# Prompt attention of a hybrid decoder trunk: five PSUM banks shared between the scores and the first pass, split 2 + 3 or 3 + 2

## The chip, the cores and the metric

One core of one Trainium2 chip. The metric is the device time of one execution in microseconds; a kernel is run several times and the median counts. Engines: TensorE (PE, matmuls; PEld is its weight load), VectorE (DVE), ScalarE (ACT), GpSimd (POOL) and the sync engine's DMA queue (SP). Line numbers (L1217) are those of the kernel.

## The reference, cut to what matters

The program is one inference step of a decoder layer. An RMSNorm and one input projection feed three groups (attention with forget gates, a state-space group, attention over a memory), for a prompt of 4096 tokens and for 8 single new tokens; an output projection, a residual and a last RMSNorm follow. The change lies in the prompt attention, of 6 heads of 64:

```python
def fox_attend(q, c_q, q_pos, k, v, c_k):
    s = jnp.einsum('bqhd,bkhd->bhqk', q, k).astype(jnp.float32) * (HEAD_DIM ** -0.5)
    s = s + jnp.swapaxes(c_q, 1, 2)[..., :, None] - jnp.swapaxes(c_k, 1, 2)[..., None, :]
    causal = jnp.arange(k.shape[1])[None, :] <= q_pos[:, None]
    s = jnp.where(causal, s, -jnp.inf)
    p = jax.nn.softmax(s, axis=-1)
    return jnp.einsum('bhqk,bkhd->bqhd', p.astype(v.dtype), v)
```

Here c is the running sum of the log forget values of a head.

## The kernel before, in words

The program runs in stages, one after another: projection of the prompt, forget gates, prompt attention (`fox_prompt`, L733 to L1275), memory attention, the state-space group, the new tokens' attention, output. Each of the eight PSUM banks holds 128 x 512 fp32 values.

**Two passes.** The prompt attention subtracts from each query's scores a maximum that is found ahead. So each head has a first pass and a main pass. The first pass (`first_pass`, L1148) computes rough scores, 128 queries by up to 512 keys at a time, with one matmul (L1158), and on the diagonal a small mask matmul (L1161). VectorE takes each chunk's maximum (L993) and, when a block of 512 queries is through, the negated maximum over chunks (L997). A transpose (L1146), a copy (L1002) and a small DMA (L863) turn it into a row that the main pass adds. A head has 144 such chunks (`pre`, `NPR`).

**The main pass.** A step (b, r) covers the 512 queries of block b and the 512 keys of group r, r up to b: 36 steps a head, in the order (0,0), (1,0), (1,1), (2,0) and so on, numbered 0 to 35; step (5,4) is 19, (6,2) is 23, (3,2) is 8, (7,0) is 28. A step has four score chunks of 128 keys by 512 queries, each of two matmuls (L1217 of the high parts, L1218 of the low parts and the offsets), and on the diagonal, where chunks get shorter, a mask matmul (L1220). ScalarE takes the exponential of a chunk (L1103) into one of 8 buffers. After the scores of step s TensorE computes the sums of step s-1: the products with the values (L1179) and with ones (L1189).

**How they are woven.** The first pass of a block runs well ahead, between the score chunks of other blocks. `COUNTS` and `NEXT` (L767, L768) say how many first-pass chunks a step has: 5 in most, 6 in step 3, 4 in steps 12, 17, 18, 23 to 25 and 30 to 32, 2 in step 35, none in steps 0 and 26 to 29. Steps 30 to 35 do those of the next head, so the last head has none there. With five, each of the first three score chunks is followed by one and the fourth by two (`cut`, L1211). The order of work on each engine is fixed by the program.

**The shared banks.** Five banks serve these two streams: score chunk n writes bank `n % SB`, first-pass chunk n writes bank `XB + n % NPRE`. TensorE may write a bank again when it has been read. These two waits are (L1216 and L1155):

```python
pe.wait_ge(ex, at(NMN, h, n - SB + 1))
pe.wait_ge(pre_max, at(NPR, h + 1, n - NPRE + 1))
```

The first waits for the exponential of chunk n - SB, the second for the maximum of chunk n - NPRE. The other three banks hold transposes, folds and rows (`TB`), the value sums (`OB`) and the ones-sums (`DB`).

**What else VectorE and ScalarE do there.** When a block's sums are complete, ScalarE copies both banks out (L1090, L1091) in the steps of `COPY`, after its second exponential of that step. TensorE folds them at the end of the step (L1199). In the step after, one of `FINISH` (2, 3, 5, 8, 12, 17, 23, 30), VectorE first takes a reciprocal of the folded bank (L1006) and a product (L1008), then the first maximum of the step, then the gating (L1015), then the other maxima. It also splits queries and keys into high and low parts (L974 to L977, L966 to L968). In the lead-in, ahead of the first step of the first head, the first pass of blocks 0 to 2 (24 chunks) runs by itself. Heads 2 to 5 are a loop on the engines; the first and the last are written out. Below, heads are counted from 1.

Of the kernel before, what the change touches and what calls it, by code (L numbers as in the profile page):

```python
# [732 lines left out]
def fox_prompt(nc, c, k_out, v_out, ssm_c, a):  # L733
# [5 lines left out]
    NG = NT // KG  # L739
    LASTB = NB - 1  # L740
    QS = 4
    SB, XB, NPRE, TB, OB, DB = 2, 2, 3, 5, 6, 7
    PS = 2 * KG
    HQ = 256
    k_h = k_out.rearrange("l o (t p) h d -> (l o h) p t d", p=P)
# [1692 lines left out]
def build(nc, a, o):  # L2438
# [16 lines left out]
    with ExitStack() as s:  # L2455
        def sb(name, shape, dt=F32):
            return s.enter_context(nc.sbuf_tensor(name, shape, dt))

        c.ident, c.identb = sb("ident", [P, P]), sb("identb", [P, P], BF16)
        c.upper, c.lower_strict = sb("upper", [P, P]), sb("lower_strict", [P, P])  # L2460
        c.mask_kq, c.mask_qk = sb("mask_kq", [P, P], BF16), sb("mask_qk", [P, P], BF16)
        c.ones = sb("ones", [P, P])
        c.minus_half = sb("minus_half", [P, 8])
        c.flogit = sb("flogit", [P, T // P, NF])
        c.negc = sb("negc", [P, NF, T // P])
        c.lfs = sb("lf_sample", [8, NF])
        c.mix_s = sb("mix_s", [P, KD, 8])
        c.bank = [s.enter_context(nc.psum_tensor(f"bank{i}", [P, 512], F32)) for i in range(8)]
        setup_constants(nc, c)
        with nc.cleanup_on_exit(), ExitStack() as s2:  # L2470
            ssm_c = SsmConstants(nc, s2)
            project_prompt(nc, c, a["x_prompt"], a["w_in"], a["g_norm"], o["k_prompt"], o["v_prompt"], ssm_c, a)
            forget_gates(nc, c, a["b_f"], o["logf_prompt"])
            fox_prompt(nc, c, o["k_prompt"], o["v_prompt"], ssm_c, a)
        memory_prompt(nc, c, a["mem_prompt"], a["g_mem"], a["w_mem_kv"], o["memk_prompt"], o["memv_prompt"],
                      lambda block: sample_project(nc, c, a, o, block))
        with nc.cleanup_on_exit(), ExitStack() as s2:
            past = Past(nc, s2, a)
            ssm(nc, c, a, o["ssm_prompt"], o["ssm_sample"], past)
            sample_attend(nc, c, a, past)  # L2480
        mix_out(nc, c, a, o["y_prompt"], o["y_sample"])
# [28 lines left out]
```

## Time and profile before

| | us |
|---|---|
| median of 3 runs | 3719.88 |
| lowest and highest | 3709.61, 3720.45 |
| the profiled execution, its own time | 3704.73 |
| its span, first to last instruction | 3703.0 |
| TensorE busy | 3288.9 |
| VectorE busy | 1744.0 |
| ScalarE busy | 975.6 |
| mean granted clock of TensorE, share of 2.4 GHz | 0.932 |

The profile is of one execution. Busy time of TensorE counts matmuls whose ends are modelled and overlap the next one's start, so it overstates; the distance between the starts of two matmuls tells more. A wait is shown in brackets, as the idle time ahead of an instruction and what ended it. Some waits show only at PEld, where the next weight load is held back while the matmul ahead still runs.

### The profile page before, as it was taken

Reading aid. Unit: us, or ns where it says so; the run is one execution under the profiler, and the core shown is the slowest. Engines: PE = TensorE matmul, PEld = TensorE weight load, DVE = VectorE, ACT = ScalarE, POOL = GpSimd, SP = SyncE. Lnnn points to the kernel's source line nnn. Section 1 sums busy time; section 2 is a strip of 40 time slices with the busy share of each in tenths; the row PEclk is TensorE's granted clock in tenths of the full one; section 3 lists DMA queues with packets and bytes.
Section 4 is the critical chain, followed back from the end, with each engine's and each line's share of the span. In section 5 each row is a group of like instructions: output and inputs, shape, how many; then the busy total and the mean of one; then the engine's idle time right before and its main releaser. Section 6 shows DMA issues by size and latency. Waiting matters only on the chain. (4 is left out here: it accounts for less than half of the span.)

```text
span 3703.0 us, 46030 instructions
## 1 busy us (share of the span) xinstructions
PE 3288.9 (89%) x15560; PEld 2102.3 (57%) x15560; DVE 1744.0 (47%) x2642; ACT 975.6 (26%) x1834; POOL 649.6 (18%) x1272
## 2 busy tenths in 40 slices
PE   7999999999959999999999999996767980479998
PEld 6888888888834444444444444442433540257776
DVE  5434443443235556566465564642763770443342
ACT  2111111111104443444444444342320110021220
POOL 0000000000036777720000000000003665000000
PEclk9999999999968999999999999998778885689999
DMA  5444553454342121120110101003116862334432
GB/s 174 162 134 160 172 160 121 166 165 137 120 68 72 52 75 54 55 73 18 39 25 21 39 18 28 17 4 134 68 46 192 265 198 84 103 120 139 133 116 74
DMA packets 325010, 370.28 MB, mean 100 GB/s; under 512 B 153524, under 2 KB 254556, under 8 KB 324772
## 3 DMA queue, kind: packets, MB, share of 16 engines
q1 hardware_dynamic: 240164, 243.75, 22.4%
q10 hardware_dynamic: 72720, 74.77, 6.2%
q0 software_dynamic: 11904, 48.87, 3.8%
q8 instruction: 131, 2.15, 0.2%
q14 instruction: 91, 0.75, 0.1%
HBM read 267.60 MB, written 99.61 MB: 99 GB/s over the span
## 5 line engine op out<-in xcount | busy, mean ns | idle before, releaser
L1103 ACT ACTIVATE p<-bank,ncol 128x512 f32<-128x512 f32 (+1 forms) x864 | 549.6, 655 | 793.5 <-PE bank L1218 595.5
L993 DVE TENSOR_REDUCE pm<-bank 128x1 f32<-128x512 f32 (+2 forms) x864 | 532.1, 643 | 338.0 <-PE bank L1158 292.4
L1179 PE MATMUL bank<-p,v_tok 128*64 128x512 f32 (+2 forms) x1728 | 412.1, 583 | 0.3 <-issue 0.3
L579 PE MATMUL bank<-xhi,whi 128*128 128x512 f32 x1024 | 410.0, 400 | 2.3 <-DVE xlo L519 1.7
L579 PE MATMUL bank<-xhi,wlo 128*128 128x512 f32 x1024 | 404.7, 395 | 0.0
L579 PE MATMUL bank<-xlo,whi 128*128 128x512 f32 x1024 | 403.3, 394 | 0.0
L1217 PE MATMUL bank<-qhi,kst 128*128 128x512 f32 (+1 forms) x864 | 381.1, 441 | 19.9 <-ACT p L1103 12.9
L1158 PE MATMUL bank<-kone,qone 66*128 66x512 f32 (+2 forms) x864 | 333.1, 408 | 27.3 <-DVE pm L993 15.8
L1218 PE MATMUL bank<-qlo,kone 66*128 66x512 f32 (+1 forms) x864 | 330.3, 382 | 0.0
L1217 PEld LDWEIGHTS bank<-qhi,kst 128*128 128x128 f32 x864 | 163.4, 189 | 250.6 <-issue 151.6
L498 DVE CAST whi<-wraw 128x3072 fp32r<-128x3072 f32 (+2 forms) x64 | 104.3, 1630 | 354.7 <-PE bank L579 354.7
L1189 PE MATMUL bank<-p,ones 128*32 128x512 f32 (+1 forms) x1728 | 234.7, 573 | 0.0
L579 PEld LDWEIGHTS bank<-xhi,wlo 128*128 128x128 f32 x1024 | 192.8, 188 | 45.5
L579 PEld LDWEIGHTS bank<-xhi,whi 128*128 128x128 f32 x1024 | 193.0, 188 | 44.8 <-issue 3.6
L579 PEld LDWEIGHTS bank<-xlo,whi 128*128 128x128 f32 x1024 | 193.6, 189 | 42.8
L1179 PEld LDWEIGHTS bank<-p,v_tok 128*64 128x64 f32 x1728 | 118.5, 138 | 171.0 <-issue 113.3
L1158 PEld LDWEIGHTS bank<-kone,qone 66*128 66x128 f32 x864 | 167.5, 196 | 80.6 <-DVE pm L993 41.9
L2412 PE MATMUL bank<-wo_hi,mx_hi 128*128 128x512 f32 x512 | 205.8, 402 | 0.8 <-DVE wo_raw L2332 0.8
L2412 PE MATMUL bank<-wo_hi,mx_lo 128*128 128x512 f32 x512 | 203.2, 397 | 0.0
L2412 PE MATMUL bank<-wo_lo,mx_hi 128*128 128x512 f32 x512 | 203.0, 396 | 0.0
L500 DVE TENSOR_TENSOR wlo<-wraw,whi 128x3072 fp32r<-128x3072 f32 (+2 forms) x64 | 198.3, 3099 | 2.2
L632 ACT ACTIVATE fstage<-bank 128x512 f32<-128x512 f32 x104 | 62.4, 600 | 455.8 <-PE bank L579 455.8
(397 smaller groups left out, 4531.9 us busy)
## 6 DMA issues: line engine op xcount, KB each, us to landing
wraw<-in_w_in SPq DMA_DIRECT2D x40, 1536.0 KB, 6.7
ssm_consts<-gp POOLq DMA_DIRECT2D x6, 3080.0 KB, 10.4
x_tok<-in_x_prompt SPq DMA_DIRECT2D x32, 512.0 KB, 5.6
wraw<-in_w_in SPq DMA_DIRECT2D x16, 1024.0 KB, 5.8
gate_t<-fstage ACTq DMA_DIRECT2D x64, 256.0 KB, 2.2
mx_x<-in_x_prompt SPq DMA_DIRECT2D x32, 512.0 KB, 3.3
out_y_prompt<-mx_xo ACTq DMA_DIRECT2D x32, 512.0 KB, 2.8
wraw<-in_w_in SPq DMA_DIRECT2D x8, 1560.0 KB, 8.3
```

Of the source, the lines that this page charges most:

```text
L498: dve.tensor_copy(hi, raw).then_inc(whi_done, 1)
L500: dve.tensor_tensor(wlo[:, slot, :, 0:w], raw, hi.bitcast(F32), ALU.subtract).then_inc(wlo_done, 1)
L579: mm = pe.matmul(dst, lhsT, rhs, start=(k == 0 and ws is whi and xs is xhi), stop=(k == KD - 1 and ws is wlo))
L632: act.activation(out, bank[:], ACT.Silu if scale is None else ACT.Copy, scale=1.0 if scale is None else scale).then_inc(evac_done, 1)
L993: dve.tensor_reduce(pm[:, b % 2, r, ch:ch + 1], c.bank[XB + n % NPRE][:, 0:w], AX.X, ALU.max).then_inc(pre_max, 1)
L1103: act.activation(p[:, n % PS, q0:512], c.bank[n % SB][:, q0:512], ACT.Exp, bias=ncol[:, KG * r + i:KG * r + i + 1]).then_inc(ex, 1)
L1158: mm = pe.matmul(bank[:, 0:w], qone[:, b % QS, q], kone[:, 512 * ch:512 * ch + w], start=True, stop=True)
L1179: pe.matmul(c.bank[OB][rows, q0:512], v[:, KG * r + i, :], p[:, (n0 + i) % PS, q0:512], start=(r == 0 and q0 == 0), stop=(r == b and i >= ...
L1189: pe.matmul(c.bank[DB][32 * i:32 * (i + 1), q0:512], c.ones[:, 0:32], p[:, (n0 + i) % PS, q0:512], start=(r == 0 and q0 == 0), stop=(r == ...
L1217: pe.matmul(bank[:, q0:512], kst[:, j * P:(j + 1) * P], qhi[:, b % QS, q0:512], start=True, stop=False)
L1218: mm = pe.matmul(bank[:, q0:512], kone[:, j * P:(j + 1) * P], qlo[:, b % QS, q0:512], start=False, stop=True)
L2412: mm = pe.matmul(c.bank[4 + 2 * (t % 2) + h][:], ms_[:, j, k, t * P:(t + 1) * P], ws_[:, k, 512 * h:512 * (h + 1)], start=(k == 0 and ws_ ...
```

## The change

One line of `fox_prompt`:

```diff
@@ -739,7 +739,7 @@
     NG = NT // KG
     LASTB = NB - 1
     QS = 4
-    SB, XB, NPRE, TB, OB, DB = 2, 2, 3, 5, 6, 7
+    SB, XB, NPRE, TB, OB, DB = 3, 3, 2, 5, 6, 7
     PS = 2 * KG
     HQ = 256
```

The scores get banks 0 to 2 in place of 0 and 1, the first pass banks 3 and 4 in place of 2 to 4. Score chunk n waits for the exponential of chunk n-3 in place of n-2, first-pass chunk n for the maximum of chunk n-2 in place of n-3. Instructions, their order and their sizes stay.

## Rows read from the trace of the kernel before

**Rows 1.** The page, busy us (share of the span), instructions.
```profile
PE 3288.9 (89%) x15560; PEld 2102.3 (57%) x15560; DVE 1744.0 (47%) x2642; ACT 975.6 (26%) x1834; POOL 649.6 (18%) x1272
```

**Rows 2.** The loop's stretch: length, busy us of PE, PEld, DVE, ACT, POOL, clock, DMA.
```profile
1120.66:2538.00 1417.34, 1381.37 (x7025) 647.03 (x7025) 763.51 (x1293) 612.95 (x999) 362.48 (x810) 0.99 0.13 37
```

**Rows 3.** Waits of TensorE's matmuls in that stretch: total us, times, longest.
```profile
PE bank L1158 <- DVE pm L993: 15.8, 35, 1.4
PE bank L1217 <- ACT p L1103: 12.9, 36, 1.3
```

**Rows 4.** Waits of TensorE's weight loads in the same stretch.
```profile
PEld bank L1217 <- ACT p L1103: 82.5, 273, 1.5
...
PEld bank L1158 <- DVE pm L993: 39.7, 72, 1.8
```

**Rows 5.** Order of time in step (5,4), head 3: start us, us, engine; TensorE, VectorE, ScalarE.
```profile
1723.22 0.40 PE L1158 MATMUL bank<-kone,qone 66*128 66x512 f32 x1
...
1724.16 0.51 PE L1217 MATMUL bank<-qhi,kst 128*128 128x512 f32 x1
1724.50 0.40 PE L1218 MATMUL bank<-qlo,kone 66*128 66x512 f32 x1
1724.74 0.39 PE L1158 MATMUL bank<-kone,qone 66*128 66x512 f32 x1
...
1725.43 0.62 PE L1158 MATMUL bank<-kone,qone 66*128 66x512 f32 x2
...
1726.09 1.94 PE L1179 MATMUL bank<-p,v_tok 128*64 128x512 f32 x8
...
1723.65 3.50 DVE L993 TENSOR_REDUCE pm<-bank 128x1 f32<-128x512 f32 x5 [1.44 <-PE bank L1158]
...
1723.42 2.90 ACT L1103 ACTIVATE p<-bank,ncol 128x512 f32<-128x512 f32 x4 [3.14 <-PE bank L1218]
```

**Rows 6.** All maxima and all exponentials: duration in ns, min/median/max, starts, forms.
```profile
L993 DVE TENSOR_REDUCE pm<-bank x864: 280/691/694, 1086.7 to 2475.4; 128x1 f32<-128x512 f32 x142, 128x1 f32<-128x128 f32 x12, 128x1 f32<-128x384 f32 x11, 128x1 f32<-128x256 f32 x8
...
L1103 ACT ACTIVATE p<-bank,ncol x864: 367/688/719, 1123.4 to 2532.8; 128x512 f32<-128x512 f32 x147, 128x256 f32<-128x256 f32 x10, 128x384 f32<-128x384 f32 x8, 128x128 f32<-128x128 f32 x8
```

**Rows 7.** Order of time in step (7,0), head 3, which has no first-pass chunk: TensorE.
```profile
1778.17 0.39 PE L1218 MATMUL bank<-qlo,kone 66*128 66x512 f32 x1
1778.88 0.51 PE L1217 MATMUL bank<-qhi,kst 128*128 128x512 f32 x1 [0.32 <-ACT p L1103]
```

**Rows 8.** Order of time in step (7,1), head 4: TensorE, then ScalarE.
```profile
2021.73 1.94 PE L1179 MATMUL bank<-p,v_tok 128*64 128x512 f32 x8
...
2020.94 0.61 ACT L1091 ACTIVATE d_parts<-bank 128x512 f32<-128x512 f32 x1
```

**Rows 9.** Order of time in step (6,2), head 3, a finishing step: TensorE, then VectorE.
```profile
1750.05 0.39 PE L1158 MATMUL bank<-kone,qone 66*128 66x512 f32 x1
...
1750.94 0.44 PE L1158 MATMUL bank<-kone,qone 66*128 66x384 f32 x1
...
1748.07 1.76 DVE L1006 RECIPROCAL rec<-bank 128x256 f32<-128x256 f32 x1 [2.83 <-PE bank L1199]
...
1750.20 0.68 DVE L993 TENSOR_REDUCE pm<-bank 128x1 f32<-128x512 f32 x1
...
1751.13 1.75 DVE L993 TENSOR_REDUCE pm<-bank 128x1 f32<-128x512 f32 x3
```

**Rows 10.** Order of time in step (3,2), head 3, a finishing step with five chunks.
```profile
1656.30 0.50 PE L1158 MATMUL bank<-kone,qone 66*128 66x512 f32 x1 [0.44 <-DVE pm L993]
```

**Rows 11.** Order of time in the lead-in, first pass of block 2: VectorE, then PEld.
```profile
1102.15 6.71 DVE L993 TENSOR_REDUCE pm<-bank 128x1 f32<-128x512 f32 x12 [0.91 <-PE bank L1158]
...
1101.31 0.93 PEld L1158 LDWEIGHTS bank<-kone,qone 66*128 66x128 f32 x3 [1.63 <-DVE qlo L977]
```

**Rows 12.** A stretch of step (1,1), head 3, by busy time; then TensorE in it.
```profile
1611.65:1615.07 3.42, 3.36 (x9) 1.06 (x9) 2.94 (x7) 0.00 (x0) 0.00 (x0) 0.50 0.02 4
...
1612.43 3.23 PE L1179 MATMUL bank<-p,v_tok 128*64 128x512 f32 x8
```

## The prediction

> **What bounds the kernel now.** I read the page first, then the split by stretches, the waits, and last the order of time inside single steps. The page says that TensorE is busy for most of the span [rows 1]. The stretches put the prompt attention's loop at 1120.66 to 2538.00 us: TensorE is busy 1381 of 1417 us, VectorE 764, ScalarE 613 [rows 2]. TensorE sets the pace there, so each pause on it counts in full, and time on the other two counts only where TensorE waits for it. The change touches two such waits. A score chunk (L1217, L1218) waits for the exponential of the chunk that had its bank; a first-pass chunk (L1158) waits for the maximum of the chunk that had its own. TensorE idles 12.9 us for the first and 15.8 us for the second [rows 3]. That understates both, since a late weight load also costs: loads of L1217 were held back 273 times, loads of L1158 72 times [rows 4].
>
> **How one wait is priced.** In step (5,4) of the third head, matmuls of 512 columns start 0.23 us apart when their weights are loaded ahead: first-pass chunk 1 at 1723.22, the third score chunk at 1724.16. Exponential 0 ended about 1724.11 (start 1723.42 plus 0.69 us, the median), the third score chunk's load was held until then, and its second matmul came at 1724.50, 0.34 us later in place of 0.23 [rows 5, 6]. So a release reaches TensorE about 0.05 us after the releaser's end, and a load that could not run ahead costs 0.10 us more.
>
> **Part one, scores from two banks to three.** Score n then waits for exponential n-3. I took the steps of a head (36) one by one, by rows like those of [rows 5, 7], on heads 2 to 5, which agree within some 0.02 us.
> - Five steps (0, 26 to 29) have no first-pass chunk. TensorE is through two score chunks in about 1.0 us and then waits: in step (7,0) the third would start at 1778.40, 0.23 after 1778.17, and starts at 1778.88 [rows 7]. That is 0.48 and 0.10 for its load. The fourth now waits for exponential 0, which ends just when it wants its load, so its 0.10 stays. In the two diagonal steps, with shorter chunks, some 0.11 less comes back. In step 29 TensorE would arrive 0.58 sooner at the sums of step 28, but they wait for ScalarE's copy, which ends at 2021.55 (2020.94 plus 0.61), so they start 0.13 earlier at most, at 2021.60 in place of 2021.73 [rows 8]. Sum 0.49 + 0.58 + 0.47 + 0.58 + 0.13 = 2.25 us a head.
> - Fourteen ordinary steps lose only the late load, 0.11 each, as step (5,4) does; five others give 0.09, 0.14, 0.03, 0.10 and 0.26. Sum 2.2 us a head.
>
> Gain 4.45 us a head. In the last head steps 30 to 34 have no chunks either and give 0.58 each, step 35 about 0.4: 3.3 in place of 0.65, so 7.1 us.
>
> **Part two, first pass from three banks to two.** Chunk n then waits for maximum n-2. There are three classes.
> - Ordinary steps with five chunks. Four slots of 0.70 us each bring one chunk, the last brings two. VectorE starts a maximum 0.43 us after its chunk's start and does five in 3.50 us, 0.70 apart, 0.69 each [rows 5, 6]. In step (5,4) chunk 4 starts at 1725.66 (0.23 behind 1725.43). Maximum 1 had ended at 1725.04; maximum 2 ends at 1725.86 (chunk 2 started at 1724.74, plus 0.43 and 0.69) [rows 5]. So chunk 4 waits until 1725.91: 0.25 and 0.10 for its load, 0.35 us. Ten steps are like this (4, 6, 7, 10, 13, 16, 19, 21, 22, 34). Steps 1, 9, 14 and 15, where a short mask matmul stands ahead, lose 0.48, 0.51, 0.50 and 0.43; steps 11 and 20, where the maximum waited for is of a narrower chunk, 0.15 each; four-chunk steps and steps 33 and 35 nothing. Sum 5.7 us.
> - Finishing steps (2, 3, 5, 8, 12, 17, 23, 30). There VectorE first takes the reciprocal of a finished block, 1.76 us, so maximum 0 is late. In step (6,2) it ends at 1750.88 (1750.20 plus 0.68). Today that holds chunk 3, which starts at 1750.94. Then it holds chunk 2, which could have gone at 1750.05, and chunk 3 waits for maximum 1, which comes after the gating and ends at 1751.81 (1751.13 plus 0.68): chunk 3 starts at 1751.87, 0.93 later [rows 9]. Steps 12, 17 and 23 are alike. With five or six chunks the last one waits for one maximum more than today: in step (3,2) chunk 4 goes at 1656.30 behind maximum 1, and would go at 1657.00 behind maximum 2 [rows 10]: 0.70, and 0.68 in steps 3 and 5. In step 2 the maximum waited for is 0.42 long; step 30 comes to 0.78. Sum 2.79 + 2.06 + 0.42 + 0.78 = 6.05 us. The scores' gain in these steps is swallowed, and I counted none.
> - The lead-in. Its 24 chunks feed VectorE without a gap (12 maxima in 6.71 us), at half clock. A chunk's maximum begins 0.84 us after its load did (1101.31 to 1102.15) [rows 11]. Two banks then give 0.05 + 0.84 + 0.69 = 1.58 us for two full chunks in place of 1.40, more with a mask: 0.1 for each of some 16 and 0.2 for 8, 3 us. Bounds: 0, if masks and narrow maxima even it out, and 9 us, at 0.4 a chunk.
>
> Loss 11.75 us a head, 0.42 less in the first (nothing to finish in step 2) and 1.13 less in the last (no chunks after step 29).
>
> **Clock.** At eight places inside the loop the granted clock falls to 1.2 GHz for some 3 us. All are in steps 0, 2, 3 and 5, behind steps with over 1 us of pauses; one in step (1,1) stretches the products of the sums to 3.23 us where step (5,4) has 1.94 [rows 5, 12]. Including the ones-sums a drop costs about 1.6 us. Pauses in steps 2, 3, 5 and 8 grow to 1.6 to 1.8 us, so I add four drops, 6 us; bounds 0 and 26 (16 drops).
>
> **The sum.** Five heads at 11.75 - 4.45 = 7.3 give 36.5, less 0.4; the last 10.6 - 7.1 = 3.5; together 39.6, with 3 and 6 about 49 us. A price not seen above: with the scores' waits gone, the loads of chunks 2 and 3 want to start 0.05 us after the maximum they wait for, on the edge of the release; I take 0, and at most 0.1 for 180 of them, 18 us. No transfer moves; the number and size of the instructions stay, and VectorE and ScalarE have slack, so nothing else is priced. The profiled execution took 3704.7 us (span 3703.0), 15 below the median of 3719.9; it would come to 3754. Carried to the median: 3768 us.
>
> **The rivals.**
> - Faster. Whoever goes by the waits gives the bank to the scores: 82.5 us of held loads against 39.7 [rows 4]. If the first pass's waits were not felt, the gains alone would stand: 5 x 4.45 + 7.1 = 29 us, less 3 for the lead-in: 3694 us. It decides where the loss per head is under 4.45 us, which asks for maxima of about 0.4 us in place of 0.69, and for finishing steps that hold nothing; [rows 5, 9] speak against both. Chance 0.03. The Trainium skill (Perfetto Trace Analysis, Identifying Performance Opportunities) says that the same gap repeated on the engine that should be saturated can mean too little PSUM for the next tile; the held score loads are such gaps, and by that page alone this case would be the forecast. [Rows 9] show the same sign for the bank that is taken away.
> - The ordinary loss does not show, say because VectorE is released sooner than its row ends: 34 us less, 3734 us. Against it: today's held chunks start 0.05 us after the row's end [rows 9]. Chance 0.04.
> - More clock drops, in several steps of each head, or the edge price: 20 to 37 us more, 3790 to 3805 us. For it: every drop in the loop lies at steps with pauses [rows 12]. Against: steps 12, 17 and 23 have none today. Chance 0.18. The Trainium skill (TensorE: Matmul & The Clock Gate, A second HAM failure mode: psum-queue depth-cycling) tells of a kernel whose small pauses between groups of matmuls, from cycling through banks, made the clock swing throughout; that would be this case.
> - Nothing measurable, gains and losses level. It would also be so if the banks did not rotate as meant; but 144 chunks a head divide by 3 and by 2, so they do. 3720 us, chance 0.04.
>
> **The numbers.** The forecast has 0.71. The range goes from 3735 (ordinary loss absent) to 3795 (clock drops or edges), leaving out the far ends. 0.3% is 11 us, about what a measurement can tell. Faster 0.03, same 0.04, slower 0.93.
>
> **What would show it.** In the profile after: waits of L1217 for ScalarE gone but for single ones in steps without chunks; waits of L1158 for VectorE at 60 us or more on TensorE and its loads; step (7,0) shorter by 0.58 us, step (5,4) longer by 0.24, step (6,2) by 0.93; a loop some 45 us longer; more drops of the clock. I am wrong if step (6,2) keeps its length, if chunk 4 of ordinary steps starts without a wait, or if ScalarE still holds scores in steps with chunks.

## The result, and the profile after

The changed kernel takes 3767.8 us (median of 4 runs, 3757.4 to 3778.87), the kernel before 3718.2 (4 runs): a ratio of 1.0138, with a 95% interval from 1.0104 to 1.0172. The prediction was 3768 us, with a range from 3735 to 3795.

The two profiled executions are further apart than the medians. The one of after took 3778.87 us, the longest of its four; the one of before took 3704.73, 13 us under the median. So the difference to explain in the traces is 74 us, and 50 us between the medians.

First the page of the changed kernel, to be held against [rows 1], then its loop's stretch, against [rows 2].

```profile
span 3776.8 us, 46026 instructions
...
PE 3325.6 (88%) x15560; PEld 2124.0 (56%) x15560; DVE 1756.5 (47%) x2642; ACT 969.9 (26%) x1834; POOL 648.2 (17%) x1272
```

```profile
1125.87:2606.86 1480.99, 1414.65 (x6997) 670.49 (x6999) 771.72 (x1293) 608.13 (x999) 360.31 (x810) 0.96 0.13 36
```

The second column is the stretch's length, the last but two the mean granted clock. Taken in the same way, from the first score matmul to the last exponential, the stretch of before was:

```profile
1120.67:2533.13 1412.46, 1376.50 (x6995) 645.71 (x6997) 763.51 (x1293) 612.95 (x999) 362.48 (x810) 0.99 0.13 38
```

The loop starts 5.2 us later and is 68.5 us longer, 73.7 us in all: the whole of the difference lies there. Its mean clock fell from 0.99 to 0.96. Next the waits, of TensorE's matmuls and then of its weight loads, for [rows 3, 4].

```profile
PE bank L1158 <- DVE pm L993: 50.9, 73, 1.9
PE bank L1217 <- issue: 4.4, 3, 1.5
...
PE bank L1217 <- ACT p L1103: 0.6, 1, 0.6
```

```profile
PEld bank L1158 <- DVE pm L993: 126.3, 200, 2.4
...
PEld bank L1217 <- ACT p L1103: 7.8, 24, 0.8
```

The wait for ScalarE is all but gone (12.9 to 0.6 us on the matmuls, 82.5 to 7.8 on the loads), the wait for VectorE has more than tripled, on the matmuls (15.8 to 50.9) and on the loads (39.7 to 126.3, 72 to 200 times). Now the three steps that the prediction priced. Step (5,4) of head 3, for [rows 5]: the matmuls of the last slot, and VectorE.

```profile
1775.67 0.40 PE L1217 MATMUL bank<-qhi,kst 128*128 128x512 f32 x1
1775.90 0.40 PE L1218 MATMUL bank<-qlo,kone 66*128 66x512 f32 x1
1776.14 0.39 PE L1158 MATMUL bank<-kone,qone 66*128 66x512 f32 x1
...
1776.83 0.98 PE L1158 MATMUL bank<-kone,qone 66*128 66x512 f32 x2
1777.65 0.27 PE L1146 MATMUL bank<-ident,nm 128*4 128x128 f32 x1
...
1775.17 3.39 DVE L993 TENSOR_REDUCE pm<-bank 128x1 f32<-128x512 f32 x5 [1.44 <-PE bank L1158]
```

The third score chunk's second matmul now follows its first by 0.23 us, where it took 0.34. The two first-pass chunks at the end cover 0.98 us in place of 0.62, so the second waits, and the row's transpose comes 0.82 us after the first of them, in place of 0.46. Then step (7,0), for [rows 7].

```profile
1830.18 0.40 PE L1218 MATMUL bank<-qlo,kone 66*128 66x512 f32 x1
1830.41 0.40 PE L1217 MATMUL bank<-qhi,kst 128*128 128x512 f32 x1
1830.64 0.39 PE L1218 MATMUL bank<-qlo,kone 66*128 66x512 f32 x1
1830.89 0.50 PE L1217 MATMUL bank<-qhi,kst 128*128 128x512 f32 x1
1831.22 0.40 PE L1218 MATMUL bank<-qlo,kone 66*128 66x512 f32 x1
```

The third score chunk starts 0.23 us behind the second; the fourth's late load stays (0.33 between its two matmuls). Step (6,2), for [rows 9]:

```profile
1802.06 0.39 PE L1218 MATMUL bank<-qlo,kone 66*128 66x512 f32 x1
1803.30 0.50 PE L1158 MATMUL bank<-kone,qone 66*128 66x512 f32 x1 [0.85 <-DVE pm L993]
...
1804.24 0.44 PE L1158 MATMUL bank<-kone,qone 66*128 66x384 f32 x1
...
1802.57 0.68 DVE L993 TENSOR_REDUCE pm<-bank 128x1 f32<-128x512 f32 x1
```

Maximum 0 ends at 1803.25, chunk 2 goes at 1803.30 and chunk 3 at 1804.24, 0.94 us behind it. The clock stands against [rows 12]: step (2,0) of head 3, with a stretch at 1.2 GHz twice as long as any in the loop before.

```profile
1661.94:1668.77 6.83, 6.83 (x23) 2.69 (x22) 1.83 (x4) 0.69 (x1) 0.00 (x0) 0.50 0.08 20
```

In the trace's record of the clock, the loop holds 24 such stretches with 95.6 us in all, where before it held 8 with 27.3. If half of that time is lost, it is 48 us against 14. Step 23 bears the half out: in heads 2 and 5, with 3.4 us at 1.2 GHz in it, it takes 8.9 us, in heads 3, 4 and 6, with none, 7.23: 1.7 us more for 3.4.

### The profile page after: what moved, and what is told of

Read it like the earlier page. It is cut to its first block and busy times, and to the rows that moved or that the text cites. A ratio compares the mean times of both kernels' runs of the same rounds, so it can differ in the third digit from the quotient of the medians.

```text
span 3776.8 us, 46026 instructions
## 1 busy us (share of the span) xinstructions
PE 3325.6 (88%) x15560; PEld 2124.0 (56%) x15560; DVE 1756.5 (47%) x2642; ACT 969.9 (26%) x1834; POOL 648.2 (17%) x1272
## 5 line engine op out<-in xcount | busy, mean ns | idle before, releaser
L1179 PE MATMUL bank<-p,v_tok 128*64 128x512 f32 (+2 forms) x1728 | 435.6, 611 | 2.9 <-issue 2.1
L1158 PE MATMUL bank<-kone,qone 66*128 66x512 f32 (+2 forms) x864 | 361.8, 425 | 72.4 <-DVE pm L993 53.0
L1217 PE MATMUL bank<-qhi,kst 128*128 128x512 f32 (+1 forms) x864 | 364.2, 422 | 6.1 <-issue 4.4
L1217 PEld LDWEIGHTS bank<-qhi,kst 128*128 128x128 f32 x864 | 165.6, 192 | 180.0 <-issue 153.1
```

The lines of the kernel that those rows point to most:

```text
L1158: mm = pe.matmul(bank[:, 0:w], qone[:, b % QS, q], kone[:, 512 * ch:512 * ch + w], start=True, stop=True)
L1179: pe.matmul(c.bank[OB][rows, q0:512], v[:, KG * r + i, :], p[:, (n0 + i) % PS, q0:512], start=(r == 0 and q0 == 0), stop=(r == b and i >= ...
L1217: pe.matmul(bank[:, q0:512], kst[:, j * P:(j + 1) * P], qhi[:, b % QS, q0:512], start=True, stop=False)
```

## The experiments

For orientation, lengths of steps in us, from the first score matmul of a step to that of the next (second lowest of heads 1 to 5), and the time at 1.2 GHz inside the loop, all from the traces (such a stretch is part of the figure in step 2 of "after" and in step 3 of "after", e1_two_two and e2_chunk). "Norm" is the edit of e3_norm. After the step's number stands the count of its first-pass chunks.

| | before | after | e1_two_two | e2_chunk | e3_norm | e5: before + norm | e6_norm_chunk |
|---|---|---|---|---|---|---|---|
| 2 (5), finishing | 8.22 | 10.19 | 8.55 | 8.65 | 7.59 | 7.50 | 7.60 |
| 3 (6), finishing | 7.30 | 9.58 | 9.24 | 11.08 | 6.64 | 6.03 | 6.65 |
| 10 (5) | 5.74 | 6.01 | 6.11 | 6.80 | 6.01 | 5.76 | 5.65 |
| 15 (5) | 5.76 | 5.99 | 6.11 | 6.77 | 5.99 | 5.77 | 5.60 |
| 18 (4) | 6.06 | 5.93 | 6.05 | 5.93 | 5.93 | 6.03 | 5.93 |
| 19 (5) | 6.31 | 6.55 | 6.68 | 6.55 | 6.55 | 6.30 | 6.55 |
| 23 (4), finishing | 6.30 | 7.23 | 7.23 | 7.22 | 5.88 | 5.99 | 5.87 |
| 28 (0) | 5.16 | 4.59 | 5.16 | 4.59 | 4.59 | 5.15 | 4.59 |
| us at 1.2 GHz in the loop | 27.3 | 95.6 | 105.8 | 119.5 | 30.7 | 17.1 | 34.1 |

**The loss alone (e1_two_two).** Two banks for each, one unused.

```diff
-    SB, XB, NPRE, TB, OB, DB = 3, 3, 2, 5, 6, 7
+    SB, XB, NPRE, TB, OB, DB = 2, 2, 2, 5, 6, 7
```

> Two banks for the scores and two for the first pass; the fifth bank stays unused. My theory (two terms that add: the first pass loses by its third bank, the scores gain by theirs) gives the loss alone: steps without first-pass chunks keep their length of before (step (7,0) 5.16 us), finishing step (6,2) takes 7.2 us, and the whole is 29 us above the changed kernel's median, about 3797 us. Rival: the third score bank is worth nothing because the first pass's waits swallow it: then this kernel stands where the changed one stands, 3768 us. A second rival, that the loss comes from which banks are used and not from their number, gives 3718 us, as before.

Measured: 3810.58 us (3803.45 to 3816.73), 1.0254 times before (1.0223 to 1.0285). Step (7,0) is back at its length of before and step (6,2) takes the 7.23 us of the changed kernel. Here is step (7,0):

```profile
1842.96 0.39 PE L1218 MATMUL bank<-qlo,kone 66*128 66x512 f32 x1
1843.66 0.50 PE L1217 MATMUL bank<-qhi,kst 128*128 128x512 f32 x1 [0.32 <-ACT p L1103]
```

Both effects are there: the changed kernel is 43 us below this one, which is the worth of the third score bank, and the one before is 91 below it (3719.34 beside it), the worth of the first pass's third bank. Here the loss shows with no gain of the scores over it: steps 10 and 15 are 0.37 and 0.35 us longer than before, for the 0.35 and 0.43 of the prediction. The 43 are 14 above the 29 expected. Between the two profiled loops it is 39 us (1519.65 against 1480.99), of which 5 are half of the 10 us more at 1.2 GHz; that leaves 34, 5 above the 29. The rest lies between the medians and is open.

**A chunk moved behind the sums (e2_chunk).**

```diff
+                    late = 1 if n1 - n0 > KG and st not in ROWS_MID else 0
-                    cut = [n0 + (n1 - n0) * i // KG for i in range(KG + 1)]
+                    cut = [n0 + (n1 - late - n0) * i // KG for i in range(KG + 1)]
...
                         sums(h, st - 1)
+                    first_pass(h + ahead, n1 - late, n1)
```

> The changed kernel, with the last of five or six first-pass chunks of a step put behind the sums instead of behind the fourth score chunk (not in steps 4, 8, 13, 19, whose row is made from it ahead of the sums). If the ordinary loss is chunk 4 waiting for maximum 2 (0.35 us a step), it goes in all those steps: 4.65 us a head, with 1.8 from the finishing steps 2, 3 and 5, together 38 us, and a few clock drops less: 3725 to 3730 us. Step (6,1) shorter by 0.35 us, step (5,4) as it is (6.55). Rival: the wait only moves on, to the next step's first chunk, since VectorE is the one that is late: then it stays at 3768 us.

Measured: 3799.7 us (3797.46 to 3813.85), 32 above the changed kernel: a miss. Steps 10 and 15 became 0.8 us longer. Order of time in step 15 of head 3, TensorE and then VectorE:

```profile
1761.75 0.50 PE L1158 MATMUL bank<-kone,qone 66*128 66x512 f32 x1
...
1765.02 0.50 PE L1158 MATMUL bank<-kone,qone 66*128 66x512 f32 x1 [0.91 <-DVE pm L993]
...
1762.29 0.69 DVE L993 TENSOR_REDUCE pm<-bank 128x1 f32<-128x512 f32 x1 [2.54 <-PE bank L1158]
1762.89 0.42 DVE L974 CAST qhi<-q 128x512 fp32r<-128x512 f32 x1
...
1763.69 0.68 DVE L977 TENSOR_TENSOR qlo<-q,qhi 64x512 fp32r<-64x512 f32 x1
1764.29 2.35 DVE L993 TENSOR_REDUCE pm<-bank 128x1 f32<-128x512 f32 x4
```

The moved chunk (1761.75) gets its maximum at 1762.29. VectorE's split of queries stands behind that maximum in its program, so it too starts late, and maximum 0 of the step waits until 1764.29. VectorE had done the split while TensorE computed sums; the move took that cover away. The rival was right that the wait only moves on, if by a road it did not name; but it gave 3768 us, and this is 32 more. Some 12 of these are half of the 24 us more at 1.2 GHz.

**The reciprocal moved behind the maxima (e3_norm).**

```diff
+                    behind = st in (2, 3, 5, 12, 17, 23)
-                    if b is not None:
+                    if b is not None and not behind:
                         normalize(h, b)
...
                     maxima(head_, n0 + 1, n1)
+                    if b is not None and behind:
+                        normalize(h, b)
+                        gated(h, b, b % NB)
```

> The changed kernel, with VectorE's reciprocal, product and gating put behind the step's maxima instead of ahead of them, in finishing steps 2, 3, 5, 12, 17 and 23. If those steps lose because maximum 0 comes late, steps 12, 17 and 23 get 1.2 us shorter each (step (6,2) 7.23 to 6.0) and 2, 3 and 5 as much, 7.2 us a head, 43 us, and the clock drops that follow their pauses go with them, 10 to 20 us more: about 3710 us. Rival: the clock drops come from the whole pattern of small pauses in every step: then about 3725 us and the drops stay. Second rival: the late fold reading holds bank 5 and TensorE waits for that instead: no gain.

Measured: 3688.96 us (3683.62 to 3691.97), 0.9927 times before (0.9899 to 0.9954), 79 us below the changed kernel. Step (6,2) of head 3, TensorE and VectorE (L1162 is the first pass in this file, L1183 the products):

```profile
1758.22 0.40 PE L1162 MATMUL bank<-kone,qone 66*128 66x512 f32 x1
...
1758.92 0.34 PE L1162 MATMUL bank<-kone,qone 66*128 66x384 f32 x1
...
1759.26 1.94 PE L1183 MATMUL bank<-p,v_tok 128*64 128x512 f32 x8
...
1757.25 2.68 DVE L993 TENSOR_REDUCE pm<-bank 128x1 f32<-128x512 f32 x4 [4.08 <-PE bank L1162]
1759.85 1.75 DVE L1006 RECIPROCAL rec<-bank 128x256 f32<-128x256 f32 x1
```

Chunks 2 and 3 run 0.70 us apart with no wait, and the reciprocal lies beside the sums. The 79 us are more than the 43 of pauses; time at 1.2 GHz fell by 65 us, which is 32 us of loss. Step 8 kept its early reciprocal, stays at 7.92 us and holds four of the seven drops that are left; the other three lie in step 0.

**Both (e4_both).** The two edits together, the diffs of e2_chunk and e3_norm on the changed kernel.

> Both of the two edits before on the changed kernel. If ordinary and finishing loss are separate terms they add: 13.4 us a head less than the changed kernel, 80 us, and clock drops mostly gone from the loop, 15 to 20 us: about 3670 us, which is below the kernel before (3718). Rival: VectorE becomes the pace in the finishing steps, its maxima and the reciprocal no longer fitting ahead of the next step's chunks: then it stays above 3700.

Measured: 3778.75 us (3766.14 to 3790.71). The terms did not add: steps 4 and 6, behind finishing steps 3 and 5, take 11.39 and 9.37 us (7.24 and 5.76 before), drops included. Step 4 of head 3, VectorE and then TensorE (L1162 is the first pass in this file):

```profile
1674.94 0.69 DVE L993 TENSOR_REDUCE pm<-bank 128x1 f32<-128x512 f32 x1 [4.24 <-PE bank L1165]
...
1675.77 1.76 DVE L1006 RECIPROCAL rec<-bank 128x256 f32<-128x256 f32 x1
...
1678.53 2.86 DVE L993 TENSOR_REDUCE pm<-bank 128x1 f32<-128x512 f32 x5
...
1679.26 0.50 PE L1162 MATMUL bank<-kone,qone 66*128 66x512 f32 x1 [2.44 <-DVE pm L993]
```

The moved chunk's maximum comes first (1674.94), the reciprocal, product and gating of step 3 stand behind it, and only then come the maxima of step 4, from 1678.53 on; chunk 2 of the step waits 2.44 us for the first of them. Steps 7, 10 and 15 lose by the split as in e2_chunk (8.35, 6.81 and 6.77 us).

**The same edit on the kernel before (e5_norm_before).** The diff of e3_norm, on the banks of before.

```diff
-    SB, XB, NPRE, TB, OB, DB = 3, 3, 2, 5, 6, 7
+    SB, XB, NPRE, TB, OB, DB = 2, 2, 3, 5, 6, 7
```

> The kernel before (2 + 3 banks) with the reciprocal, product and gating put behind the maxima in steps 2, 3, 5, 12, 17 and 23. If my two terms are right, both kernels lose their finishing waits by this, and what is left between them is ordinary loss 5.7 us plus 1.5 us in steps 8 and 30 against the scores' gain 4.45 us and some 0.1 more in each finishing step, about 2 us a head, plus 3 to 5 us of lead-in: this kernel then takes 3675 to 3682 us, 7 to 14 below the changed kernel with the same edit (3689). Rival: with the finishing waits gone the scores' bank is worth more than the first pass's third: then this kernel is above 3689 us.

Measured: 3676.07 us (3673.21 to 3678.65), 0.9898 times before (0.9862 to 0.9935). It falls into the expected 3675 to 3682 and is the fastest kernel of this study. The verdict on the split of the banks is the same with the finishing waits removed on both sides: 2 + 3 beats 3 + 2 by 13 us (11 by the ratios, 0.9898 against 0.9927, each to the kernel before beside it). Its waits on the loads of L1221 (the scores in this file) are those of before, those for VectorE a third:

```profile
PEld bank L1221 <- ACT p L1107: 82.0, 271, 1.4
...
PEld bank L1162 <- DVE pm L993: 12.4, 19, 2.2
```

**The moved chunk with its cover restored (e6_norm_chunk).** On e3_norm; VectorE takes the last maximum after its splits.

```diff
+    LATE = (1, 6, 7, 9, 10, 14, 15, 16, 21, 22, 34)
...
+                    late = 1 if n1 - n0 > KG and st in LATE else 0
-                    maxima(head_, n0 + 1, n1)
+                    maxima(head_, n0 + 1, n1 - late)
...
                             row(h + 1, ROWS_END[st])
+                    maxima(head_, n1 - late, n1)
```

> The changed kernel with the reciprocal behind the maxima (as the run at 3689) and the last first-pass chunk behind the sums in steps 1, 6, 7, 9, 10, 14, 15, 16, 21, 22 and 34 only, with VectorE doing its splitting of queries and keys ahead of that last maximum. Moving the chunk alone had cost 0.8 us in steps 7, 10 and 15, which follow a step with a query split. If that was the split pushed behind the late maximum, steps 7, 10 and 15 now stay at 7.53, 6.01 and 5.99 or lose 0.3 us, and the whole is 15 to 20 us below 3689: about 3671 us. Rival: the chunk behind the sums hurts the next step by itself (its maximum runs into chunk 0's): then 3689 or more.

Measured: 3682.77 us (3675.39 to 3690.86; 6 runs), 6 below e3_norm, with ranges that overlap. By the steps the theory holds: step 10 takes 5.65 us and step 15 5.60, 0.36 and 0.39 below the changed kernel and not 0.8 above it, which shows the split as the cause of the miss above. But step 1 grew by 0.09 and step 7 by 0.06, and the sum over the steps is 2.3 us a head where I expected some 3. Step 8 gives nothing and costs nothing by the moved chunk ahead of it: where no drop falls into it (heads 3 and 6) it takes 7.92 us as in e3_norm, but for head 2 with 8.80. The profiled loop is 11.0 us shorter than that of e3_norm (1391.81 against 1402.78), with 3.4 us more at 1.2 GHz; between the medians 6 are left.

**Pauses or clock (e7_norm_early, e8_norm_later).** The edit of e3_norm in steps 2, 3 and 5 only, and in steps 12, 17 and 23 only.

```diff
-                    behind = st in (2, 3, 5, 12, 17, 23)
+                    behind = st in (2, 3, 5)
```

```diff
-                    behind = st in (2, 3, 5, 12, 17, 23)
+                    behind = st in (12, 17, 23)
```

> The changed kernel, with the reciprocal behind the maxima in steps 2, 3 and 5 only. By pauses alone these steps and steps 12, 17 and 23 are worth about the same, 3.6 and 3.9 us a head. If the clock drops follow the pauses of steps 2, 3 and 5, this one takes them away as well (up to 16 drops of about 1.7 us): 3768 less 21 less 20 to 27, about 3722 us. If drops do not matter for the time, about 3746 us.

> The changed kernel, with the reciprocal behind the maxima in steps 12, 17 and 23 only. By pauses alone 3.85 us a head, 23 us; the drops in steps 2, 3 and 5 stay, at most three in steps 19 and 23 go: about 3742 us, some 20 us above the run with steps 2, 3 and 5. If drops do not matter, the two are within 3 us of each other.

Measured: 3721.0 us (3711.45 to 3734.14, 10 runs) and 3750.3 us (3745.38 to 3752.98, 4 runs). The ranges are apart, where pauses alone asked for the two within a few us of each other. The first lies where it was expected; the second is 8 us above: 17 us below the changed kernel, where the pauses alone were put at 23. The loops of the two, in that order:

```profile
1127.14:2555.11 1427.97, 1379.49 (x6997) 662.50 (x6999) 775.02 (x1293) 608.40 (x999) 360.11 (x810) 0.98 0.13 37
```

```profile
1127.66:2583.99 1456.33, 1403.29 (x6997) 673.44 (x6999) 779.82 (x1293) 608.75 (x999) 361.68 (x810) 0.96 0.13 36
```

The first has 30.7 us at 1.2 GHz, the second 95.6: 32 us of lost time, against 28 us between the loops and 29 between the medians. In the second, 13 of the 21 drops lie in steps 2, 3 and 5; the first has none there. So most drops come with the pauses of these steps, and they count in full. Against the loop of the changed kernel (1480.99 us, 95.6 at 1.2 GHz) the second is 24.7 us shorter with the same time at 1.2 GHz: by the traces steps 12, 17 and 23 (1.35, 1.14 and 1.35 us shorter) gave the 23 us in full. What is missing lies between the medians; the profiled execution of the changed kernel is 11 us above its own.

**The lead-in (e9_lead).** Three banks for the first 24 chunks of the changed kernel, as before.

```diff
+    def ring(h, n):
+        return (2, 3) if isinstance(h, int) and h == 0 and n < pre_end[2] else (XB, NPRE)
```

> The changed kernel, but the 24 chunks of the lead-in rotate through three banks (2, 3, 4) as before; the loop keeps 3 + 2. If the later start of the loop (1125.9 against 1120.7 us) is the second bank's round trip in the lead-in, the first score matmul starts at about 1120.5 us; the twelve maxima of block 2 take 6.7 us again. The whole would be 3763 us, which one look cannot tell from 3768. Rival: the later start comes from what runs beside it, and stays at 1124 to 1127 us.

Measured: 3767.43 us, a single run. The maxima of block 2, in the changed kernel (first and last, twelve in all) and in this one:

```profile
1105.10 1.68 DVE L993 TENSOR_REDUCE pm<-bank 128x1 f32<-128x512 f32 x3 [0.90 <-PE bank L1158]
...
1113.37 0.69 DVE L993 TENSOR_REDUCE pm<-bank 128x1 f32<-128x512 f32 x1 [0.17 <-PE bank L1161]
```

```profile
1103.07 6.71 DVE L998 TENSOR_REDUCE pm<-bank 128x1 f32<-128x512 f32 x12 [0.91 <-PE bank L1164]
```

Two banks need 8.96 us (1105.10 to 1114.06), three need 6.71 as in [rows 11]. The loop starts at 1121.58 us; in the eight kernels with two banks there it starts between 1123.4 and 1127.8, in the two with 2 + 3 banks at 1120.3 and 1120.7, and in e10_all below, with three banks in the lead-in too, at 1121.4. The cause is right; the time expected was 1.1 early, and the maxima of block 2 began 0.9 us later here than in the kernel before.

**All that helped 3 + 2 (e10_all).** The edits of e6_norm_chunk without steps 1 and 7, and of e9_lead.

```diff
-    LATE = (1, 6, 7, 9, 10, 14, 15, 16, 21, 22, 34)
+    LATE = (6, 9, 10, 14, 15, 16, 21, 22, 34)
```

> The changed kernel with all that helped it: reciprocal behind the maxima in steps 2, 3, 5, 12, 17, 23, the last chunk behind the sums in steps 6, 9, 10, 14, 15, 16, 21, 22 and 34 (not in 1 and 7, where it gained nothing), three banks in the lead-in. From 3683 us less 5 for the lead-in and 1 for steps 1 and 7: 3677 us. That would be level with the kernel before after the one edit to its finishing steps (3676 us): two plus three banks need no moved chunk to get there. Rival: fewer pauses in step 7 spare the clock drop of step 8, about 1.7 us in each of several heads: then 3668 us.

Measured: 3681.32 us (3672.86 to 3683.74), 0.9911 times before (0.9880 to 0.9941): level with e6_norm_chunk (3682.77), 4 above the 3677 expected, and 5 above the 3676 of 2 + 3 with one edit, with ranges that overlap. The rival with 3668 is out.

## Why the prediction was right, point by point

- **One wait's price, and the rhythm.** Right. Release after 0.05 us and 0.10 for the load give the readings above. Step (5,4) grew by 0.24 us as said, step (6,2) by 0.93, step (7,0) shrank by 0.57 for 0.58.
- **Scores.** Right: waits of L1217 for ScalarE are 0.6 us on the matmuls and 7.8 on the loads. Steps 0, 26, 27, 28 and 29 gave 0.49, 0.58, 0.48, 0.57 and 0.09, 2.2 us a head for 2.25.
- **First pass, ordinary.** Right in size. Step (5,4) and its like grew by 0.24 to 0.27 net of the scores' gain, step 34 by 0.18. The loss by itself can be read from e1_two_two against the kernel before: 0.34 to 0.37 in these steps for 0.35 (step 34: 0.27), in steps 9 and 14 0.51 for 0.51 and 0.50, in steps 1 and 15 0.40 and 0.35 for 0.48 and 0.43, in step 20 0.09 for 0.15.
- **First pass, finishing.** Right: step 23 grew by 0.93 us, steps 12 and 17 by 0.94, step 30 by 0.77 for 0.78, step 8 by 0.60 for 0.70. I had given these steps no gain from the scores; step 8 shows a tenth, and so does step 5 in the one head where neither trace has a drop in it (0.59 for 0.68). With half of the time at 1.2 GHz taken out, the loop lost about 6.5 us a head where I said 7.3, some 35 us for 39.6.
- **Lead-in.** 5.2 us for 3. The term that was short is the round trip of two banks, 2.25 us more for the twelve chunks of block 2 alone; in the changed kernel's trace VectorE's gaps there, 0.17 to 0.50 us, stand at the chunks beside a mask. The sum is inside the bounds of 0 and 9.
- **Clock.** Here I was wrong in size. I added four drops, 6 us. Between the two profiled executions it is 34 us (half of 95.6 less half of 27.3), and with 35 for the steps and 5 for the lead-in it makes the 74 us. Between the medians, where the kernel before has more drops than its profiled execution (mean clock at most 0.930 in 29 of the 31 runs of it that stand beside the experiments, 0.932 in that one), about 10 are left for it, by subtraction; no trace of a median run checks that share. So the steps' term was some 5 us too large and those of the clock and the lead-in some 6 too small. That these errors cancel to within 1 us of the forecast is luck. For the profiled execution the prediction had 3754 us, 25 below the 3778.87, and for the loop some 45 us more where it is 68.5; nearly all of that is the clock. Of the rivals, the one with more drops was true in part: they came in steps 0, 2, 3, 5, 7, 8, 19 and 23, not throughout. The Trainium skill (TensorE: Matmul & The Clock Gate, A second HAM failure mode: psum-queue depth-cycling) says that small pauses between groups of matmuls can make the clock swing. The trace agrees for steps 2, 3 and 5, where 16 of 18 saw a drop, and speaks against it for ordinary steps with their 0.35 us of pause: two of those saw one in all, both in head 1.
- **The faster rival.** It went by the sum of the waits, 82.5 us against 39.7. The runs put the worth of a third bank at 43 us for the scores (e1_two_two against the changed kernel) and at about 90 for the first pass (e1_two_two against the kernel before). The waits of before had been measured with two banks on one side and three on the other, so they told what each stream still lacked, and nothing of what a bank taken away would cost.

## What to carry to other kernels

When buffers are dealt out between two streams, the wait shown for the stream with more of them says nothing about what it would wait with one less: take the step's times and ask when each reader ends. The stream whose reader has other work in its queue needs the spare buffer. And before a bank is moved, look whether the long piece of work that makes the reader late can be put behind it: here that was worth 41 us (3717.4 to 3676.1) with three banks for the first pass, and 79 with two.

## What the runs showed of the hardware that I had not expected

The clock costs as much as the pauses that bring it down. In the changed kernel 16 of the 18 steps 2, 3 and 5 hold a stretch at 1.2 GHz; taking the pauses of these three steps away gave 47 us (3768 to 3721; 53 between the profiled loops, 32 of them half of the time at 1.2 GHz), where the pauses themselves were worth 21. Steps 12, 17 and 23, each about 1 us longer by its pause, had two such stretches in 18, and taking their pauses away gave 24.7 us of the profiled loop, with no change in the time at 1.2 GHz (17 us between the medians, 3768 to 3750, where I had put 26). The size of the longest pause hardly sets the two groups apart: in the changed kernel's trace TensorE idles 0.85 us at a stretch in steps 12 and 23 and 0.65 in step 17, 0.85 to 0.88 in steps 2 and 5, and 1.3 in step 3. What does was not tried.
